# Products that spread a norm weight, loads issued one by one, and turns of queries, keys and forget sums on VectorE in the first pass

### What is the reference?

```python
# first layer: 16 "mla" heads and 16 "fox" heads, in groups of four
h = rms_norm(x, mix_norm_g)
q_b = rms_norm(fq, fox_q_norm_g); k_b = rms_norm(fk, fox_k_norm_g)
cum_log_f = cumsum(log_sigmoid(f_logit + b_forget), axis=1)
s = einsum('bqhd,bkhd->bhqk', q_b, k_b) * scale + cum_q[..., :, None] - cum_keys[:, :, None, :]
s = where(mask, s, -inf); p = softmax(s)
y = einsum('bhqk,bkhd->bqhd', p, v)
x = x + (concat(y_a, y_b) * gates) @ w_out
h2 = rms_norm(x, ffn_norm_g)                  # (h2)[t] * u[e] summed, gelu, times v[e], summed
x = x + peer_ffn(h2, w_peer_q, sub_keys, u, v)  # 128 rows of u and 128 of v for each token
# hybrid layers: attention, dilated attention, and
h = depthwise_conv(u * sigmoid(glu), taps=31) + b
h = silu(layer_norm(h, ln_g, ln_b)) @ w_pw    # mean and variance over 512 channels
x = layer_norm(ALPHA * x + y, ln_g, ln_b)
```

### What does the change do?

In the first pass (`t == 0`, all groups of heads but the last) VectorE turns queries and keys in place of TensorE and PSUM. The forget sums of the keys are spread, turned and combined with the mask once for each fox group on VectorE, and TensorE's product for them is left out. TensorE's scores come one unit later. For the experts of block 1, TensorE spreads `ffn_norm_g` over the partitions by products with the identity, where it turned `hT` back before. In the hybrid layers of block 1 VectorE adds up the four channel chunks, and TensorE makes one product for a mean or a variance, not four. At the start, `x` comes in two halves and the identity and the first norm weight in one load; GpSimd's loads wait for the first unit. The four loads of layer-norm rows (1 MB each) are issued at four places. `MIX2` moves expert rows between stages, with the same sums.

```diff
-MIX2 = [[20, 37, 59], [43, 36, 49]]
+MIX2 = [[20, 33, 63], [43, 32, 53]]
...
+        maskF = v3(wk(512, 1024), P)
...
+        def turned(t, g):
+
+            return t == 0 and g < N1 - 1
...
                 if kind == "fox":
                     for j in range(HG):
                         h = 4 * i + j
-                        own.add(V.scalar_tensor_tensor(out=W4[:, j, :], in0=X[:, j, :], scalar=Fq[:, t, h:h + 1], in1=mask[:, S - n:S],
+                        own.add(V.scalar_tensor_tensor(out=W4[:, j, :], in0=X[:, j, :], scalar=Fq[:, t, h:h + 1],
+                                                       in1=mask if t else maskF[:, j, :],
                                                        op0=ALU.add, op1=ALU.add))
...
+            def forget_mask(i):
+
+                own.add(V.tensor_copy(kT1, rep(Fq[:, 0, 4 * i:4 * i + 4], P)))
+                own.own()
+                turn(maskF, kT1)
+                link(V.scalar_tensor_tensor(out=maskF, in0=maskF, scalar=-1.0, in1=over(mask[:, P:S], HG), op0=ALU.mult, op1=ALU.add))
...
+                    if t == 0 and kind == "fox":
+                        forget_mask(i)
...
-                    take_kT(kind, t, i, 0)
+                    if turned(t, g):
+                        turn(qT, q192[:, :, 0:P] if kind == "mla" else v3(q_raw, P))
+                        dve.sem_inc(q_turned, 1)
+                        kT = key_parts(kind, i, 0, t)[-1]
+                        turn(kT, v3(k_raw, P))
+                        V.tensor_scalar(kT, kT, col("fk_g" if kind == "fox" else "mk_g"), None, ALU.mult).then_inc(kT_ready, 1)
+                    else:
+                        take_kT(kind, t, i, 0)
                     mix(at_r)
-                    if kind == "fox":
+                    if t == 0 and kind == "fox":
+                        pass
+                    elif kind == "fox":
...
+                else:
+                    mix(0.4)
                 for d in range(4):
                     w = slice(512 * d, 512 * (d + 1))
                     if t == 1:
-                        dve.wait_ge(h2T_done, d + 1)
-                        V.tensor_scalar(hrow[:, 1, w], psX[:, d % 2, :], rsh[:, 1:2], None, ALU.mult).then_inc(h2T_taken, 1)
-                        continue
-                    own.add(V.scalar_tensor_tensor(out=hrow[:, t, w], in0=x_sb[:, t, w], scalar=rsh[:, t:t + 1], in1=grow[:, w],
-                                                   op0=ALU.mult, op1=ALU.mult))
+                        dve.wait_ge(gain_done, d + 1)
+                    own.add(V.scalar_tensor_tensor(out=hrow[:, t, w], in0=x_sb[:, t, w], scalar=rsh[:, t:t + 1],
+                                                   in1=psO[:, d, :] if t else grow[:, w], op0=ALU.mult, op1=ALU.mult))
...
-                    dve.wait_ge(h2T_taken, 4)
+                    dve.sem_inc(gain_taken, 1)
...
+                        if t == 1:
+                            dve.wait_ge(conv_done, l + 1)
+                            link(V.tensor_reduce(crs, cacc.rearrange("p c s -> p s c"), AX, ALU.add))
+                            dve.sem_inc(csum_ready, 1)
...
+                            dve.wait_ge(csq_ready, r)
+                            link(V.tensor_reduce(cmean, csq.rearrange("p c s -> p s c"), AX, ALU.add))
+                            dve.sem_inc(csum_ready, 1)
...
-            pool.wait_ge(x_in, 16)
-            pool.dma_start(kst[:, P:NKONST], a["konst"][:, P:NKONST]).then_inc(k_in, 16)
-            pool.dma_start(cols[:, DC:NCOLS], a["cols"][:, DC:NCOLS]).then_inc(k_in, 16)
+            pool.wait_ge(arrived[0], 16)
+            pool.dma_start(kst[:, P + DC:NKONST], a["konst"][:, P + DC:NKONST]).then_inc(k_in, 16)
+            pool.dma_start(cols[:, :], a["cols"]).then_inc(k_in, 16)
...
-            sp.dma_start(x_sb[:, 0, :], a["x"][:, 0, :]).then_inc(x_in, 16)
+            sp.dma_start(x_sb[:, 0, 0:D // 2], a["x"][:, 0, 0:D // 2]).then_inc(x_left_in, 16)
+            sp.dma_start(x_sb[:, 0, D // 2:D], a["x"][:, 0, D // 2:D]).then_inc(x_in, 16)
...
-                act.dma_start(kst[:, 0:P], a["konst"][:, 0:P]).then_inc(first_in, 16)
-                act.dma_start(cols[:, 0:DC], a["cols"][:, 0:DC]).then_inc(first_in, 16)
+                act.dma_start(kst[:, 0:P + DC], a["konst"][:, 0:P + DC]).then_inc(first_in, 16)
...
-                    take_qT("fq_g" if kind == "fox" else "mq_g")
+                    if turned(t, g):
+                        seen["turned"] += 1
+                        act.wait_ge(q_turned, seen["turned"])
+                        A(qT, qT, ACT.Copy, scale=col("fq_g" if kind == "fox" else "mq_g")).then_inc(qT_ready, 1)
+                    else:
+                        take_qT("fq_g" if kind == "fox" else "mq_g")
...
-                    for dst, name, at_ in ((ln_g, "ln_g", D), (ln_b, "ln_b", D), (ln_g0, "ln_g", 0), (ln_b0, "ln_b", 0)):
-                        act.dma_start(dst, bass.AP(tensor=a[name].tensor, offset=at_, ap=[[0, P], [1, D]])).then_inc(lnrow_in, 16)
-                A(u_n, taken(("b", l, t, "u", 0)), ACT.Copy).then_inc(chunk_taken, 1)
...
+                    if r == 3 and g < 2:
+                        ln_row((ln_g, ln_g0)[g], "ln_g", (D, 0)[g])
...
+                    if r == 3 and g < 2:
+                        ln_row((ln_b, ln_b0)[g], "ln_b", (D, 0)[g])
...
+            def ln_row(dst, name, at_):
+
+                act.dma_start(dst, bass.AP(tensor=a[name].tensor, offset=at_, ap=[[0, P], [1, D]])).then_inc(lnrow_in, 16)
...
-                if kind == "fox":
+                plain = kind != "fox" or t == 0
+                if not plain:
                     n_["rhs"] += 1
...
-                        pe.wait_ge(qk_ready, n_["l1"])
                         if g == 0:
                             pe.wait_ge(f_ready, t + 1)
-                        a_step(kind)
+                        if turned(t, g):
+                            no_a_step()
+                        else:
+                            pe.wait_ge(qk_ready, n_["l1"])
+                            a_step(kind)
...
-                            outs(0, 1, g)
+                            b_at = 2 if turned(t, g) else 1
+                            outs(0, b_at, g)
                             b_step(kind, t, i, 0, 0)
-                            outs(1, 4, g)
+                            outs(b_at, 4, g)
...
+                            b_at = 2 if turned(t, g) else 1
+                            units(c, 0, b_at, 4, hT, begun=t == 1)
                             b_step(kind, t, i, 0, 0)
-                            units(c, 1, 3, 4, hT, begun=True)
+                            units(c, b_at, 3, 4, hT, begun=True)
...
+                        if turned(t, g):
+                            outs(0, 2, g)
+                            pe.wait_ge(qk_ready, n_["l1"])
+                            r_step()
+                            no_a_step()
+                            outs(2, 4, g)
+                            b_step(kind, t, i, 0, 0)
+                            units(c, 2, 3, 4, hT, begun=True)
+                            c_move(t)
+                            units(c, 3, 4, 4, hT, begun=True)
+                            continue
...
             def experts(t, split):
...
-                x_first(split, x_sb[:, t, :], lambda r: pe.wait_ge(x_added, 4 * t + r + 1), ("e", t, "pq", 0))
+                x_first(split, x_sb[:, t, :], lambda r: pe.wait_ge(x_added, 4 * t + r + 1), ("e", t, "pq", 0),
+                        gain_over if t == 1 else None)
...
+            def gain_over():
+
+                for d in range(4):
                     for j in range(4):
-                        last = TR(psX[:, r % 2, P * j:P * (j + 1)], hT[:, 4 * r + j, :], ident)
-                    last.then_inc(h2T_done, 1)
+                        last = MM(psO[:, d, P * j:P * (j + 1)], col("ffn_g", 4 * d + j).to_broadcast([P, P]), ident, start=True, stop=True)
+                    last.then_inc(gain_done, 1)
...
+                        if t:
+                            pe.wait_ge(csum_ready, 2 * l + 1)
+                            MM(psX[:, 1, 0:P], ones, crs, start=True, stop=True).then_inc(cm_done, 1)
...
+                        if t:
+                            pe.wait_ge(csum_ready, 2 * l + 2)
+                            MM(psX[:, 1, P:2 * P], ones, cmean, start=True, stop=True).then_inc(cv_done, 1)
```

More of the change, by code:

```diff
@@ L48 @@
     NCOLS += _n
-KONST = [("ident", P), ("ones", P), ("tri", P), ("aid", P), ("mask", S), ("iota", TOPK), ("eps6", 1), ("eps5", 1),
+KONST = [("ident", P), ("mix_g", DC), ("ones", P), ("tri", P), ("aid", P), ("mask", S), ("iota", TOPK), ("eps6", 1), ("eps5", 1),
          ("lsc128", 1), ("lsc192", 1), ("one", 1)]
@@ L201, in col @@
         def col(name, i=0):
+            if name == "mix_g":
+                return kst[:, KOL[name] + i:KOL[name] + i + 1]
             return cols[:, COL[name] + i:COL[name] + i + 1]
@@ L284, in build @@
         bgrow = rows[:, 0:2, :].rearrange("p a d -> p (a d)")
```

(60 more changed lines are left out.)

7 lines of the change are left out of this document (4 added, 3 removed).

### What did one profiled run look like?

The page is one execution under the profiler, slowest core; times in us unless marked ns, Lnnn a source line. Parts: engine busy times, 40 slices in busy tenths (PEclk is TensorE's granted clock), DMA queues, the critical chain, the costliest instruction groups (busy, mean ns, idle before and its releaser), DMA issues.

```text
span 3229.6 us, 19340 instructions
## 1 busy us (share of the span) xinstructions
PE 2475.9 (77%) x6564; PEld 1172.0 (36%) x6564; DVE 1874.4 (58%) x2830; ACT 459.2 (14%) x1126; POOL 928.7 (29%) x649
## 2 busy tenths in 40 slices
PE   8999999837757767576788276555645689999998
PEld 4444444413323333233333123222322234444443
DVE  1332333967576576665698857674985653452533
ACT  3222122111101110111101001010100111111111
POOL 0000000345343344333333334431432323500710
PEclk9999999967878888887999698788878889999999
DMA  9888887999999999999999999999999998887886
GB/s 333 279 293 274 286 284 275 418 421 418 421 416 420 422 417 421 422 421 417 356 416 421 404 422 421 422 413 421 421 400 422 421 376 331 290 293 274 279 285 232
DMA packets 169553, 1193.46 MB, mean 370 GB/s; under 512 B 18600, under 2 KB 22328, under 8 KB 25328
## 3 DMA queue, kind: packets, MB, share of 16 engines
q1 hardware_dynamic: 90320, 644.13, 52.6%
q0 software_dynamic: 74192, 538.86, 40.3%
q10 hardware_dynamic: 4944, 9.25, 0.8%
HBM read 1190.07 MB, written 2.10 MB: 369 GB/s over the span
## 4 chain that ended last, share of the span: by engine, by line
DMA 20%; PE 17%; DVE 10%; issue 2%; POOL 2%; ACT 0%; DVEq 0%; ACTq 0%
PE psP L1339 13%; DMA rows<-in_peer_v,tk 11%; DMA rows<-in_peer_u,tk 8%; DVE x_sb L371 3%; PE psO L1373 3%; DVE rows L363 2%; POOL rows L944 2%; DVE work L387 1%; PE psO L1381 1%; DMA hrow<-in_peer_u,tk 1%; DVE hrow L363 0%; DMA ring<-in_w 0%; PE psX L1470 0%; POOL hrow L944 0%; DVE kv L676 0%
## 5 line engine op out<-in xcount | busy, mean ns | idle before, releaser
L1339 PE MATMUL psP<-ring,hT 128*128 128x512 f32 x3584 | 1636.2, 611 | 109.4 <-DMA ring<-in_w 104.8
L1339 PEld LDWEIGHTS psP<-ring,hT 128*128 128x128 f32 x3584 | 685.9, 196 | 990.2 <-issue 812.5
L371 DVE SCALAR_TENSOR_TENSOR x_sb<-rows,tk,x_sb 128x2048 f32<-128x2048 f32 x223 | 524.4, 2351 | 237.8 <-DMA rows<-in_peer_v,tk 218.2
L944 POOL DMA_INDIRECT rows<-in_peer_u,tk x222 | 349.4, 1574 | 1074.6 <-DVEq L732 553.4
L363 DVE CUSTOM_DVE_ANT_0 rows<-rows,hrow 128x2048 f32<-128x2048 f32 x222 | 504.0, 2291 | 207.0 <-DMA rows<-in_peer_u,tk 202.4
L944 POOL DMA_INDIRECT rows<-in_peer_v,tk x223 | 332.5, 1491 | 576.6 <-DVE x_sb L371 511.1
L1373 PE MATMUL psO<-ring,work 128*128 128x512 f32 x832 | 384.2, 615 | 0.5 <-DMA ring<-in_w 0.5
L409 DVE STREAM_TRANSPOSE work<-work 32x128 f32<-32x128 f32 (+1 forms) x640 | 206.4, 323 | 147.4 <-ACT work L1235 87.7
L1373 PEld LDWEIGHTS psO<-ring,work 128*128 128x128 f32 x832 | 161.4, 199 | 187.4 <-issue 186.0
L1480 PE MATMUL psX<-kst,work 128*128 128x128 f32 x68 | 17.9, 415 | 253.0 <-DVEq L526 201.7
L1065 ACT ACTIVATE work<-work,small 128x256 f32<-128x256 f32 (+1 forms) x128 | 56.6, 444 | 481.0 <-DVEq L505 481.0
(11 more groups left out here) (352 smaller groups left out, 1622.6 us busy)
## 6 DMA issues: line engine op xcount, KB each, us to landing
ring<-in_w SPq DMA_DIRECT2D x572, 1024.0 KB, 9.0
ring<-in_wq SPq DMA_DIRECT2D x32, 1024.0 KB, 5.0
ring<-in_w SPq DMA_DIRECT2D x8, 512.0 KB, 5.4
rows<-in_peer_v,tk POOLq DMA_INDIRECT x223, 21.6
rows<-in_peer_u,tk POOLq DMA_INDIRECT x222, 20.1
x_sb<-in_x SPq DMA_DIRECT2D x2, 1024.0 KB, 5.9
rows<-in_gate_bias SPq DMA_DIRECT2D x1, 2048.0 KB, 12.2
work<-in_sub_keys ACTq DMA_DIRECT2D x2, 1024.0 KB, 7.9
```

Source lines behind the costliest of these rows:

```text
L371: V.scalar_tensor_tensor(out=x_sb[:, t, :], in0=row_buf(n), scalar=dots[t][:, k:k + 1], in1=x_sb[:, t, :], op0=ALU.mult, op1=ALU.add).then ...
L944: pool.indirect_dma_start(out=row_buf(n), out_offset=None, in_=a["peer_u" if s < SLOTS else "peer_v"], in_offset=bass.IndirectOffsetOnAxis ...
L1339: last = MM(psP[:, c % 2, 0:wide], src[:, kk, :], w[:, k, :], start=(kk == 0 and not begun), stop=(kk == 4 * nu - 1))
```

### What were the times without the change?

| what | value |
| --- | --- |
| time, median of 3 runs (lowest to highest) | 3230.13 us (3229.79 to 3232.44) |
| the profiled execution: time, span | 3231.43 us, 3229.6 us |
| busy share of the span: TensorE matmul, VectorE, ScalarE, GpSimd | 77%, 58%, 14%, 29% |
| 0 to 20 us: TensorE busy, DMA share | 10.69 us, 0.90 |
| 760 to 1280 us: TensorE busy, DMA share, GB/s | 363.16 us of 520, 1.01, 420 |
| 1560 to 1600 us: the same | 36.83 us of 40, 0.93, 377 |
| 1600 to 2480 us: the same | 528.26 us of 880, 1.01, 417 |
| 2760 to 3230 us: the same | 455.19 us of 470, 0.79, 275 |

### Did it help?

The edit saved 0.71% of the run time.

The changed kernel takes 3206.92 us (median of 6 runs, 3205.8 to 3215.46) against 3230.37 us for the kernel before in the same comparisons: the ratio is 0.9929, 95% interval 0.9919 to 0.9939. The profiled execution took 3207.08 us, with a span of 3205.3 us. The span fell by 24.3 us.

| stretch (us) | before | after | difference |
| --- | --- | --- | --- |
| start to the first forget sums on TensorE | 75.35 | 73.06 | -2.3 |
| from there to the last products of the first pass | 431.62 | 421.21 | -10.4 |
| from there to the first gather | 56.14 | 56.14 | 0.0 |
| first gather to the end of the last fold (the middle) | 2078.6 | 2073.7 | -4.9 |
| last fold to the end (the tail) | 587.9 | 581.2 | -6.7 |

A forecast was written before the change was run, and what follows sets the result against it. TensorE was taken to bound the first pass and the part after 2640 us, full DMA engines the stretch between. First pass 9 us, start 2, ring waits 3, fewer products 2, spread weight 1: 17 us, so 3213 us, range 3203 to 3223.

The forecast's parts named there:

- TensorE sets the pace of the first pass, so each small step that leaves it is won.: First pass: turns of seven groups win 6 us, the forget product in four groups 4, less 1 for late groups: 9 us.
- VectorE has the turned keys ready 2 us ahead of TensorE.: First pass, group shown: keys turned by VectorE ready near 433.4 us, TensorE asks for them near 435.3, 2 us to spare.
- The strongest way to a slower kernel: First pass: VectorE about 4 us late with turned keys, seven groups stall TensorE 28 us, about 3241 us; chance of slower 0.05.
- The middle passes a gain on, since its DMA engines are full and its bytes are the same.: From the first pass to about 2640 us: DMA engines full, bytes unchanged, so the first pass's 9 us arrive at the end.
- Spreading the norm weight by products may win 1 us, read from a DMA share of 0.93.: Spreading the weight by products, where the DMA engines dip to 0.93, may win 1 us.
- After the last fold, loads one by one win 3 us and fewer products 2 us.: After 2640 us: ring waits beside layer-norm loads, 3.8 us, mostly go, winning 3 us; twelve short products fewer win 2.
- The start wins 2 us.: Start: TensorE waits 8.8 us for the norm weights; one merged load and half of x should win about 2 us.
- The expert rows moved between stages count for nothing.: The shifted expert rows were counted as winning nothing.

### Why was the prediction right, and which of its terms were too small?

The kernel became 23.5 us faster (3230.37 to 3206.92 us), where 17 were forecast with a range of 7 to 27. The largest part is the main cause: in the first pass TensorE no longer turns queries and keys or makes the forget product, and VectorE, which has time to spare there, does it in its place. With this alone, TensorE's stretch from the first forget sums to the last products of the pass is 421.21 us; with everything else of the change but without this, it is 431.62 us, as in the kernel before. At the end of the kernel the 10.4 us were worth 7.4 us alone (3223.28 us) and 8.4 us as the last part added (3217.31 without it, 3206.92 with it), both by the ratios to the kernel before on the same chip, whose intervals leave 3 us of room either way for the first and some 5 for the second. Of the 24.3 us by which the profiled span fell, 7.3 were not forecast: 3.9 in the middle (from the first gather to the end of the last fold), 1.7 in the tail behind it, 1.4 in the first pass and 0.3 at the start.

- *TensorE sets the pace of the first pass, so each small step that leaves it is won.* Right. Forecast were 6 us for the turns and 4 for the forget product, less 1 us for groups where VectorE would be late; measured were 10.4. No group was late, so the 1 us was taken off for nothing; all that TensorE gained in waits is 0.44 us for ScalarE, once, at 106 us.
- *VectorE has the turned keys ready 2 us ahead of TensorE.* Right: in the fox group that was looked at, they are ready 2.15 us before TensorE reads them; over the seven groups the slack runs from 0.8 us (93.50 to 94.31 us, the first fox group) to 3.5 us. The strongest way to a slower kernel, a stall in every group, didn't come: VectorE's 11 us of turns end at 422.97 us, and the two units of weights that TensorE does first last from 418.25 to 425.12 us. A TensorE turn of four heads takes 0.44 us, half of the 0.88 us from 428.83 to 429.71 us in the trace before, and VectorE's takes 5.31 us in 16 instructions, each of which turns one 32x32 block of the four heads; the slower engine was the better place since only the other one was busy.
- The Trainium skill, "VectorE: DVE Perf Modes", in "Rules for kernel authors", would turn 128x128 on TensorE if PSUM will do as the destination. In this trace TensorE's turn is the shorter one, 0.44 us against 5.31 us for four heads; on the place, the measured 10.4 us decide for VectorE in this stretch.
- *The middle passes a gain on, since its DMA engines are full and its bytes are the same.* Right in the main: with the turns alone added the first gather comes 9.4 us sooner and the last fold ends 8.7 us sooner; with the turns alone left out, 10.1 and 7.7 us later.
- *Spreading the norm weight by products may win 1 us, read from a DMA share of 0.93.* This step was mis-sized most: the middle became 4.9 us shorter, and with `hT` turned back as before, and no rows folded ahead of it, 6.4 us longer (2073.7 to 2080.1 us; 3214.14 us in all). The forecast didn't price the four rows that the change folds ahead of the normed rows (`mix(0.4)`), and the term was taken from the stretch of 1560 to 1600 us, at the end of the dip. From 1520 to 1580 us the DMA engines moved 327 GB/s where they moved 421 around it, and GpSimd issued no gather for 46.6 us, because VectorE, which works in order, stood before the normed rows and folded nothing. The products let VectorE fold again 12.7 us after the sum in place of 26.5, and the gathers stop for 32.9 us. So the gain isn't TensorE's time (its 32 matmul records of the spread take 3.73 us, the two turns back took 1.04 us each), but the sooner return of the gathers in a stretch where the DMA engines otherwise move 421 GB/s.
- *After the last fold, loads one by one win 3 us and fewer products 2 us.* The mechanism was right, the size too small: 6.7 us. With the loads put together again, TensorE waits 3.5 us for the ring, its granted clock is 0.79 over the 8 us behind the longer wait and 1.00 before it, and this stretch takes 587.2 us, not 581.2. The forecast counted the waits that stood in the rows, 3.8 us, less a rest that was thought to stay; nothing stayed. Each of the four sums takes TensorE 0.23 us where it took 0.90, which is 2.7 us. A sum and the weights behind it, before and after:

```profile
2839.24 1.05 PE L1713 MATMUL psX<-work,kst 128*128 128x128 f32 x8
2840.14 7.03 PE L1339 MATMUL psP<-ring,hT 128*128 128x512 f32 x16
```

```profile
2817.66 0.38 PE L1768 MATMUL psX<-work,kst 128*128 128x128 f32 x2
2817.89 7.03 PE L1384 MATMUL psP<-ring,hT 128*128 128x512 f32 x16
```

- The Trainium skill, "DMA: Bandwidth & Descriptors", in "Issuing engines are not separate DMA queues", says that transfers issued by ScalarE, SyncE or GpSimd run on the same 16 DMA engines and interleave. The trace agrees: ScalarE's loads of 1 MB, four at once, took 16.6 and 20.9 us to land where single ones took 8.0, and SyncE's units for the ring came late meanwhile.
- *The start wins 2 us.* It won 2.3 at the first forget sums, from a first product that begins 3.6 us sooner. That the number fits is partly luck, as two differences of this one execution nearly cancel: the first eight matmuls of the ring took 3.70 us, 4.86 in the kernel before, and behind a wait of 2.48 us the granted clock was 0.50 for 3 us, so that 32 matmuls took 15.59 us, 13.97 at a clock of 1.00 in the kernel before.
- *The expert rows moved between stages count for nothing.* Right: with the old division the middle takes 2074.0 us against 2073.7; no gain can be seen.

What stays open: how the gain of the middle divides between the spread weight and the four rows folded early (with the spread weight alone the middle took 2076.1 us and the kernel 3207.8 us, within its interval of the changed kernel), and whether the middle keeps 1 or 2 of the first pass's 10.4 us.

### What carries over to other kernels?

Move a step from the engine that sets the pace to one with idle time even if that engine needs twelve times as long, as long as its consumer can be given other work for that time; count the slack between the moved result and its reader first. When transfers are the limit, look for the stretches in which they stop and for the engine whose wait holds the buffers: what that wait is for may be a small product that can come from somewhere else. Here the gathers stood still for 46.6 us, and for 18 of them VectorE waited for such a product. Large loads that nobody needs yet belong one at a time between the units of a stream (6.0 us here), and a dip has to be read over its whole length before it is priced.

### What did the runs show that was not expected?

The start of an execution scatters more than the rest: the first forget sums came between 72.5 and 76.9 us in the six profiled executions with the new start. TensorE took 3.70 to 6.30 us for the first eight matmuls of the ring, and why is open; the 32 matmuls behind its wait for the ring took 13.97 us in four of the six, at a granted clock of 1.00, and 15.59 and 17.01 us in the two in which the clock went down to 0.50 (1.2 GHz) there. Against that, the stretch behind the forget sums was 421.21 us in each of the six with the turns on VectorE. VectorE had 330 us of work in 620 us of that pass where it had 245 in 640, and none of it shows in TensorE's idle time.
